# Row halves, column quarters and running sums in PSUM in a hybrid convolution, RWKV-7 and mixture-of-experts layer

**Profiler page.** One profiled execution on the slowest core, in us unless ns is written; L12 is line 12 of the kernel. 1 busy time (PEld: TensorE's weight loads), 2 busy tenths in 40 slices (PEclk: granted clock), 3 DMA queues, 4 the chain that ended last, 5 costly groups with the idle time before them and its releaser, 6 DMA issues.

```text
span 1259.7 us, 15273 instructions
## 1 busy us (share of the span) xinstructions
PE 1175.4 (93%) x6048; PEld 556.2 (44%) x6048; DVE 413.3 (33%) x940; ACT 209.0 (17%) x457; POOL 89.1 (7%) x118
## 2 busy tenths in 40 slices
PE   4999999999999999999999999989999999999996
PEld 2886887784533333333323333333433333333332
DVE  0598768755432121212121221212121221212123
ACT  2411333332311111010101011111101011111102
POOL 2002543330000000000000000000000000000001
PEclk9999999999999999999999999999999999999999
DMA  9910363309899999999999999999999999999994
GB/s 360 354 49 16 156 268 134 135 6 383 309 408 430 433 429 430 428 431 430 430 430 436 429 430 431 432 414 425 428 431 435 431 433 427 428 432 433 424 426 187
DMA packets 34762, 452.15 MB, mean 359 GB/s; under 512 B 4488, under 2 KB 5016, under 8 KB 13736
## 3 DMA queue, kind: packets, MB, share of 16 engines
q1 hardware_dynamic: 33936, 450.78, 85.2%
q0 software_dynamic: 480, 0.80, 0.2%
q10 hardware_dynamic: 312, 0.11, 0.0%
HBM read 450.37 MB, written 1.31 MB: 359 GB/s over the span
## 4 chain that ended last, share of the span: by engine, by line
PE 54%; DMA 40%; DVE 3%; issue 1%; SPq 0%; ACT 0%; DVEq 0%; ACTq 0%
DMA ring<-in_w_gu 39%; PE bank L539 24%; PE bank L573 5%; PE bank L656 4%; PE bank L872 2%; DMA ring<-in_ada_w 2%; PE bank L758 2%; PE bank L768 1%; PE bank L506 1%; PE bank L496 1%; PE bank L666 1%; PE bank L767 1%; PE bank L651 1%; PE bank L707 1%; PE bank L526 1%
## 5 line engine op out<-in xcount | busy, mean ns | idle before, releaser
L539 PE MATMUL bank<-ring,front 128*64 128x512 f32 x2048 | 470.1, 615 | 37.1 <-DMA ring<-in_w_gu 37.1
L539 PEld LDWEIGHTS bank<-ring,front 128*64 128x64 f32 x2048 | 146.4, 141 | 358.5 <-issue 291.1
L1346 DVE TENSOR_SCALAR front<-bank 128x512 f32<-128x512 f32 x32 | 22.1, 692 | 516.2 <-PE bank L539 516.2
L573 PE MATMUL bank<-front 128*64 128x512 f32 x512 | 113.4, 595 | 8.1 <-ACT front L997 8.1
L573 PE MATMUL bank<-ring,front 128*64 128x512 f32 x512 | 113.4, 595 | 5.2 <-ACT front L997 5.2
L989 ACT ACTIVATE front<-front 128x512 f32<-128x512 f32 x32 | 20.1, 630 | 522.7 <-DVE front L1346 522.7
L1369 DVE COPY front<-bank 64x512 f32<-64x512 f32 x32 | 21.9, 683 | 165.0 <-PE bank L573 165.0
L1305 POOL TENSOR_TENSOR front<-front 128x512 f32<-128x512 f32 x4 | 5.4, 1377 | 929.0 <-DVE front L1338 929.0
L573 PEld LDWEIGHTS bank<-front 128*64 128x64 f32 x512 | 35.3, 137 | 75.9 <-issue 64.0
L573 PEld LDWEIGHTS bank<-ring,front 128*64 128x64 f32 x512 | 36.4, 137 | 71.9 <-issue 71.4
L506 PE MATMUL bank<-front 128*128 128x512 f32 x136 | 62.9, 605 | 0.9 <-DVE front L1369 0.9
(11 more groups left out here) (259 smaller groups left out, 1047.8 us busy)
## 6 DMA issues: line engine op xcount, KB each, us to landing
ring<-in_w_gu SPq DMA_DIRECT2D x54, 4096.0 KB
ring<-in_w_down SPq DMA_DIRECT2D x32, 2048.0 KB, 20.2
front<-in_w_down SPq DMA_DIRECT2D x32, 2048.0 KB, 19.7
ring<-in_w_gu SPq DMA_DIRECT2D x18, 2048.0 KB
ring<-in_ada_w SPq DMA_DIRECT2D x24, 1024.0 KB, 10.5
ring<-in_w_in SPq DMA_DIRECT2D x5, 2048.0 KB, 20.0
ring<-in_w_out SPq DMA_DIRECT2D x1, 4096.0 KB, 13.3
ring<-in_w_gu SPq DMA_DIRECT2D x4, 1024.0 KB
```

The costliest lines, as they stand in the source:

```text
L539: last = pe.matmul(ps[r][64 * hf:64 * hf + 64, :], xT[:, k, S * q:S * q + S], wgu[:, k, r * F + hf * 512:r * F + hf * 512 + 512], start=Fa ...
L573: last = pe.matmul(ps[2][64 * c:64 * c + 64, :], actT[:, m, 64 * hf:64 * hf + 64], wdn[q][hf][:, m, c * 512:(c + 1) * 512], start=(k == 0) ...
L1346: v.tensor_scalar(glu, ps[0], 7.0, None, ALU.min).then_inc(s["glu_ready"], 1)
```

**Timings so far.**

| what | value |
|---|---|
| median of 3 runs | 1261.44 us (1258.94 to 1263.35) |
| the profiled execution: its own time | 1261.47 us |
| its span in the profile | 1259.7 us |
| TensorE (PE) busy | 1175.4 us (93%) |
| VectorE (DVE) busy | 413.3 us (33%) |
| ScalarE (ACT) busy | 209.0 us (17%) |
| GpSimd (POOL) busy | 89.1 us (7%) |
| moved by DMA | 452.15 MB, mean 359 GB/s |
| chain that ended last | PE 54%, DMA 40%, DVE 3% |

**Computes.**

```python
# decay and in-context rate of each direction d: low-rank factors of 64
w_raw = p['rw_w0'][d] + jnp.tanh(h @ p['rw_w1'][d]) @ p['rw_w2'][d]
a = jax.nn.sigmoid((p['rw_a0'][d] + (h @ p['rw_a1'][d]) @ p['rw_a2'][d]).astype(f32)).reshape(shp)

# router
logits = (tok @ p['router_w'] + p['router_b']).astype(jnp.float32)
top_val, top_idx = lax.top_k(logits, TOP_K)
gate = jax.nn.softmax(top_val, axis=-1)

# end of the layer
x = x + gt2 * rms_norm(routed_ffn(h2, p), p['post_ffn_g'])
```

**Change tried.** The second low-rank factors lie without padding, direction 0 on partitions 0 to 63 and direction 1 on 64 to 127, and each product reads its own 64 rows. The router's products swap their operands: the router matrix is stationary, and the eight chunks go to four column quarters of the array; ScalarE copies the four partial results, and one more product sums and turns them. On VectorE the gates of both groups come behind the choices of both. At the end TensorE puts the running sums into PSUM by an identity product and the last outputs are added onto them there; VectorE multiplies from PSUM. The last gate's rows are written to DRAM by GpSimd's DMA queue ahead of the experts and read back, spread over the partitions, by SyncE's queue behind the last gate product. GpSimd's products, the spread by TensorE and its copies on ScalarE go.

```diff
-        w2p = view(r_L[:, 3072:4096], "p (d n) -> p d n", d=2)
-        a2p = view(r_L[:, 4096:5120], "p (d n) -> p d n", d=2)
+        w2, a2 = r_L[:, 3072:3584], r_L[:, 3584:4096]
...
-                sp.dma_start(w2p[64 * d:64 * d + 64, d, :], w2_in[d]).then_inc(s["in_lora2"], 16)
-                sp.dma_start(a2p[64 * d:64 * d + 64, d, :], a2_in[d]).then_inc(s["in_lora2"], 16)
+            sp.dma_start(w2, w2_in.rearrange("d l n -> (d l) n")).then_inc(s["in_lora2"], 16)
+            sp.dma_start(a2, a2_in.rearrange("d l n -> (d l) n")).then_inc(s["in_lora2"], 16)
...
+                sp.wait_ge(s["gu_used"], (N // S) * (E * KC))
+            with sp.Else():
+                sp.wait_ge(s["gu_used"], E * KC)
+            sp.wait_ge(s["mod_out"], 64)
+            for n in range(4):
+                sp.dma_start(gt2b[:, n, :], mod_rows[2 + n % 2, n // 2, 1].partition_broadcast(P)).then_inc(s["gt2b"], 16)
...
-        def combine(pe, number):
+        def combine(pe, number, on_sums=False):
...
                     pe.matmul(ps[4 + 2 * g + c], GT[:, g, :], outp[:, c * 512:(c + 1) * 512],
-                              start=True, stop=True).then_inc(s["combined"], 1)
+                              start=not on_sums, stop=True, skip_group_check=on_sums).then_inc(s["combined"], 1)
+
+        def put_sums(pe, n):
+
+            g, c = divmod(n, 2)
+            pe.matmul(ps[4 + n], ident, yacc[:, g, c * 512:(c + 1) * 512], start=True, stop=True)
...
                     pe.wait_ge(s["y_added"], n * 4 + 4)
-                    spread_to(pe, 1, 2, 1, (4, 5)).then_inc(s["gtb"], 1)
+                    put_sums(pe, 0)
...
+                    if last_pair:
+                        pe.wait_ge(s["glu_ready"], n * 2 + 2)
                     for g in range(G):
-                        last = pe.transpose(ps[6][:, g * P:(g + 1) * P], selg[:, g].rearrange("p q s -> p (q s)"), ident)
+                        last = pe.transpose(ps[0 if last_pair else 6][:, g * P:(g + 1) * P],
+                                            selg[:, g].rearrange("p q s -> p (q s)"), ident)
...
-                        pe.wait_ge(s["glu_ready"], n * 2 + 2)
-                        spread_to(pe, 1, 2, 0, (0, 7)).then_inc(s["gtb"], 1)
+                        for m in range(1, 4):
+                            put_sums(pe, m)
...
-                    w2 = w2p if kind == "w" else a2p
-                    last = pe.matmul(out[:, 0:N], w2[:, d, q * P:(q + 1) * P], mids[:, "wa".index(kind), :],
+                    rows = slice(LORA * d, LORA * d + LORA)
+                    second = w2 if kind == "w" else a2
+                    last = pe.matmul(out[:, 0:N], second[rows, q * P:(q + 1) * P], mids[rows, "wa".index(kind), :],
                                      start=True, stop=True)
...
-                    last = pe.matmul(ps[g][:, 0:E], h2T[:, c, g * T:(g + 1) * T], rw[:, c, :],
-                                     start=(c == 0), stop=(c == KC - 1))
+                    j = c % 4
+                    last = pe.matmul(ps[g][E * j:E * j + E, 0:T], rw[:, c, :], h2T[:, c, g * T:(g + 1) * T],
+                                     start=(c < 4), stop=(c >= 4), skip_group_check=True)
                 last.then_inc(s["logits"], 1)
+
+            def sum_logits(g):
+
+                pe.wait_ge(s["part_ev"], g + 1)
+                pe.matmul(ps[g][:, T:T + E], partT[:, g, :], const[:, K_E2:K_E2 + E], start=True, stop=True)\
+                    .then_inc(s["logits"], 1)
...
             keep_clock(1)
+            sum_logits(0)
             turn_h2(1)
...
             logits(1)
+            sum_logits(1)
...
-                if q == 1 and last_pair:
-                    a.wait_ge(s["gtb"], turn * 2 + 3)
-                    for g in range(G):
-                        for c in range(2):
-                            a.activation(gt2s[g][:, c, :], ps[(0, 7, 4, 5)[2 * g + c]], ACT.Copy).then_inc(s["gt2b"], 1)
...
+            def take_part(g):
+
+                a.wait_ge(s["logits"], 2 * g + 1)
+                a.activation(partT[:, g, :], ps[g][:, 0:T], ACT.Copy).then_inc(s["part_ev"], 1)
+
+            take_part(0)
             a.activation(ssx[:, 2:3], ssx[:, 0:1], ACT.Exp)
             take_h2T(1)
+            take_part(1)
...
-                    a.wait_ge(s["y_sum"], n + 1)
-                    a.activation(junk[:, cols], yacc[:, g, cols], ACT.Square, accum_out=ssm[:, n:n + 1]).then_inc(s["mix_ss"], 1)
+                    a.wait_ge(s["mul1"], 4 + n + 1)
+                    a.activation(junk[:, cols], ps[4 + n], ACT.Square, accum_out=ssm[:, n:n + 1]).then_inc(s["mix_ss"], 1)
...
-            po.memset(r_L[:, 3072:5120], 0.0).then_inc(s["pool_zero"], 1)
...
+            po.wait_ge(s["mod"], 2)
+            for j in range(4):
+                po.dma_start(mod_rows[j], mod[32 * j:32 * j + G]).then_inc(s["mod_out"], 16)
...
-            po.wait_ge(s["gt2b"], 4)
-            for n in range(4):
-                g, cols = n // 2, slice(n % 2 * 512, n % 2 * 512 + 512)
-                po.wait_ge(s["y_sum"], n + 1)
-                po.tensor_tensor(scaled[:, g, cols], yacc[:, g, cols], gt2s[g][:, n % 2, :], ALU.mult).then_inc(s["mul1"], 1)
...
+            v.wait_ge(s["gt2b"], 64)
             for n in range(4):
                 g, cols = n // 2, slice(n % 2 * 512, n % 2 * 512 + 512)
                 v.wait_ge(s["combined"], number * 4 - 3 + n)
-                v.tensor_tensor(yacc[:, g, cols], yacc[:, g, cols], ps[4 + n], ALU.add).then_inc(s["y_sum"], 1)
+                v.tensor_tensor(scaled[:, g, cols], ps[4 + n], gt2b[:, n, :], ALU.mult).then_inc(s["mul1"], 1)
...
-                if g == 1:
-                    choose_bias(v, 0)
+            choose_bias(v, 0)
+            for g in range(G):
                 v.wait_ge(s["expm"], g + 1)
                 v.tensor_tensor(ex[:, g, :], ex[:, g, :], sel_m[:, g, :], ALU.mult).then_inc(s["v_step"], v_at.mark("exm"))
```

More of the change, by code:

```diff
@@ L113, in build @@
         top = [0]
+        mod_rows = nc.dram_tensor("mod_rows", (4, G, 2, 512), FP32).ap()
         def take(words):
@@ L229, in build @@
         h2T = hT
+        partT = view(r_kk[:, 512:768], "p (g t) -> p g t", g=G)
         scaled = h2
@@ L245, in build @@
         xT = view(r_V, "p (c s) -> p c s", c=KC)
-        gt2s = [view(a, "p (c n) -> p c n", c=2) for a in (r_r, r_V)]
+        gt2b = view(ring[:, 0:2048], "p (n d) -> p n d", n=4)
         glu, lin = r_r[:, 0:512], r_r[:, 512:1024]
@@ L283, in build @@
             silu_sig silu rs_x xn xT_tr ada0_acc mod0 mod0_tr modT hT_a hT_v l2_mm pre scan a_sig pool_zero in_mask il_id
-            kv_mm kk_raw kk_sq kk_mm kk_sqrt kk ex kdb prep_s prep s0_in rsum m_mm m_ev bt_mm bt_ev il ltn
+            kv_mm kk_raw kk_sq kk_mm kk_sqrt kk ex kdb prep_s prep s0_in rsum part_ev m_mm m_ev bt_mm bt_ev il ltn
             yx_ev p_mm p_ev e_mm w_mm w_ev sa_mm sa_ev y_mm o_ev st_mm st_ev ada_acc mod_t mod conv
@@ L289, in build @@
             lin_ready sig_done act_tmp act_ready act_tr actT_ready dn_used outp_ready gt_tr gt_ready
-            lsum bsel_ready selg_ready combined y_added shifted x1_ss sel_half fin v_step a_step po_step gtb_ev y_sum gt2b""".split()
+            lsum bsel_ready selg_ready combined y_added shifted x1_ss sel_half fin v_step a_step po_step gtb_ev mod_out gt2b""".split()
         assert len(set(names)) == len(names)
@@ L361, in _ @@
             sp.dma_start(chan, chan_in).then_inc(s["in_chan"], 16)
-            for d in range(2):
-                if d == 0:
-                    sp.wait_ge(s["pool_zero"], 1)
-                sp.dma_start(w2p[64 * d:64 * d + 64, d, :], w2_in[d]).then_inc(s["in_lora2"], 16)
-                sp.dma_start(a2p[64 * d:64 * d + 64, d, :], a2_in[d]).then_inc(s["in_lora2"], 16)
+            sp.dma_start(w2, w2_in.rearrange("d l n -> (d l) n")).then_inc(s["in_lora2"], 16)
+            sp.dma_start(a2, a2_in.rearrange("d l n -> (d l) n")).then_inc(s["in_lora2"], 16)
             sp.dma_start(g2, g2_in).then_inc(s["in_lora2"], 16)
@@ L413, in _ @@
             load_gu(sp, 0, 1)
-            sp.wait_ge(s["logits"], G)
+            sp.wait_ge(s["logits"], 2 * G)
             load_dn(sp, 1, 1, 1)
@@ L479, in _ @@
             sp.wait_ge(s["stored"], 96)
-        def spread_to(pe, b, j0, g, banks):
-            for c in range(2):
[L485 to L489, removed]
         def gather(pe, number):
@@ L575, in pe_pair @@
                     last.then_inc(s["dn_used"], 1)
-            if last_pair:
-                pe.wait_ge(s["gt2b"], turn * 4 + 4)
         @block.tensor
@@ L639, in _ @@
                 elif kind in "wa":
-                    pe.wait_ge(s["in_lora2"], 80)
+                    pe.wait_ge(s["in_lora2"], 48)
                     pe.wait_ge(s["a_sig"], 3)
-                    w2 = w2p if kind == "w" else a2p
-                    last = pe.matmul(out[:, 0:N], w2[:, d, q * P:(q + 1) * P], mids[:, "wa".index(kind), :],
+                    rows = slice(LORA * d, LORA * d + LORA)
```

(17 more changed lines are left out.)

**Estimate beforehand.** TensorE was taken to bound the kernel near 50 us, a DMA-paced weight stream from the experts on. Low-rank 2.5, router 0 and end 1.5 made 4.0 us off 1261.44: 1257.4 us, between 1255.0 and 1260.6.

**Effect.** Change in run time: -0.4%.

The changed kernel takes 1254.62 us, the median of 14 runs (1252.08 to 1258.48). Fourteen runs of the kernel before, beside them, have a median of 1259.20 us (1255.86 to 1267.28). The ratio is 0.996 with an interval of 0.9946 to 0.9974: 0.26% to 0.54% faster. The three runs from which the time before was first told are among the fourteen; their median of 1261.44 us lies 2.2 us above that of all.

A forecast was written before the change was run, and what follows sets the result against it.

The forecast's parts named there:

- The starting value: Time of the kernel before, from which the forecast took 4.0 us: 1261.44 us, the median of three runs.
- Low-rank factors: Sixteen low-rank products over row halves: 3.9 us instead of 7.14, 3.2 us less, of which 2.5 us were counted.
- VectorE's taps: Convolution taps filling VectorE through the projections may set part of the pace; 2.5 us counted instead of 3.2.
- Router: Logits before the experts: eight products in quarters, perhaps 0.7 us instead of 1.80; net zero, within 0.5 us.
- copy, summing product and handovers: At the router: ScalarE's copy, a summing product and two handovers take about as much as the quarters save.
- The feared 0.5 us for the gates behind both choices: Before expert 0, which waits for both gates: a cost of 0.5 us, part of the slower case, chance 0.04.
- End: Behind the last expert: about 2.1 us won by VectorE, about 0.6 us lost on TensorE; net 1.5 us.
- Three sums put into PSUM by TensorE: At the end: 0.92 us each, keeping TensorE busy about 0.6 us past the transposing of the activations.
- GpSimd's four products: At the end, from 1249.71 to 1255.11: reading PSUM at once, VectorE would finish about 2.1 us earlier.
- The broadcast rows: Rows fetched for the end: some 12 us to land; several us late in the slower case, chance 0.04.

**Why the time came out below the range.**

The kernel before takes 1259.20 us (median of 14 runs), the changed one 1254.62 us, ratio 0.996 (0.9946 to 0.9974). Main cause of the 4.6 us between the medians (3.3 to 6.8 us by the interval): less time in three stages on the chain that ended last, 2.47 us at the low-rank factors, 0.34 us at the router and 1.57 us behind the last expert, 4.4 us together by the traces. With the padded factors put back alone the kernel took 1256.50 us; with the old end put back alone 1256.19 us; the kernel before, timed beside these two, took 1258.62 us. The forecast was 1257.4 us, between 1255.0 and 1260.6.

**The starting value: the step that failed.** The forecast took 4.0 us off 1261.44 us, the median of three runs from 1258.94 to 1263.35. Fourteen runs gave 1259.20 us, and 23 further runs 1258.62 us. The same 4.0 us off 1259.20 give 1255.2 us, 0.6 us from what was measured. The measured 4.4 us off 1261.44 would still have given 1257.0 us. The range allowed 2.4 us below the forecast, hardly more than the 2.2 us by which the starting value alone was off. So the lower bound, 1255.0, lay 0.4 us above the result. The change itself was sized at 0.3%; it measured 0.4% (0.26% to 0.54%). The spread behind the starting value goes with TensorE's granted clock: of the 23 runs of the kernel before, the seven with a mean clock of 0.983 or less took 1260.14 to 1263.22 us, the fourteen at 0.985 or 0.986 took 1255.78 to 1259.51 us.

**Low-rank factors, forecast 2.5 us: 2.47 us, though the terms were off.** The forecast put sixteen products at 3.9 us by eight others over row halves (1.93 us) so that 3.2 us would be saved, and gave 0.7 us of it back because ScalarE might keep up only in part and VectorE's taps might set part of the pace. Measured:

```profile
43.52 4.48 PE L643 MATMUL bank<-front 64*128 64x256 f32 x32 [0.57 <-ACT front L1055]
44.22 3.02 ACT L1057 ACTIVATE front<-bank,front 128x256 f32<-128x256 f32 x8 [0.85 <-PE bank L643]
...
47.92 2.24 PEld L656 LDWEIGHTS bank<-front,ring 128*128 128x128 f32 x11 [0.33 <-ACT front L1059]
```

These are timeline rows of the changed kernel. The products took 4.48 us, 2.66 less and not 3.2. The limit was ScalarE: in the trace the products start 0.22 us apart up to 46.0 us, but 0.36 us apart from 46.2 us on, which is the step at which ScalarE begins one bank after the other (eight in 3.02 us). It works on until 50.16 us, and the first projection waits 0.33 us for it to free a bank. On that limit the Trainium skill says in TensorEngine Tiling (Array Packing), section Performance Considerations: "Tiling speeds up TensorE but not PSUM evacuation". The trace agrees, with the products' step of 0.36 us and the 0.33 us that TensorE waits for ScalarE. The projections took 0.20 us more than before, which leaves 2.47. So less was saved than forecast (2.66 for 3.2) and less was given back (0.20 for 0.7), and that the two errors cancel is luck. VectorE took none of it back: the head sums came 59.92 us behind the first low-rank product instead of 62.39, and the recurrence behind them took 218.76 us for 218.79, so all of it was passed on.

**Router, forecast zero within 0.5 us: 0.34 us.** The term that was too large is the price of copy, summing product and handovers, put at about the 1.1 us that the quarters save. The products fell from 1.80 to 0.69 us as forecast, and of 1.11 us 0.34 were left, so the rest costs 0.77. The chain of the changed kernel shows it, the copy on ScalarE and the summing product, with 0.07 us of handovers:

```profile
322.91 0.28 ACT front L1178
...
323.24 0.42 PE bank L904 x2
```

The feared 0.5 us for the gates behind both choices did not come: with the old products and the new order the stage took 6.66 us, with both old 6.65.

**End, forecast 1.5 us: 1.57 us, by another way than forecast.** Three sums put into PSUM by TensorE did delay its transposes, by 0.41 us: 0.56 us from VectorE's last activation (1230.98 + 1.05) to 1232.59, where it was 0.15 before; 0.6 us were forecast. From the last combining products to the end of the span there are 9.99 us (1251.4 - 1241.41) instead of 11.96, so 1.97 us were won against 2.1 forecast. The forecast looked for them in GpSimd's four products, which VectorE would no longer follow when it reads PSUM at once. They are not there: the first addition to the residual starts 4.5 us behind the start of the last combining products in both kernels (1247.74 to 1252.25, 1241.41 to 1245.91). The gain, 1.93 of the 1.97 us, lies in VectorE's first two additions. In the timeline of the kernel before:

```profile
1252.25 1.75 DVE L1753 SCALAR_TENSOR_TENSOR front<-front 128x512 f32<-128x512 f32 x1
...
1253.98 1.68 DVE L1753 SCALAR_TENSOR_TENSOR front<-front 128x512 f32<-128x512 f32 x1
```

They took 1.75 and 1.68 us while GpSimd multiplied; with the old end put back alone they took 1.75 and 1.68 us again. Without GpSimd they take 0.75 and 0.74 us, and before, too, the last two, behind GpSimd's end at 1255.11, took 1.42 us together. These two began when the second was done (1255.66) and not when GpSimd was. So the size came near for a reason that the forecast did not have. The Trainium skill, SBUF — State Buffer, section SBUF: two separate sides, calls the port pair of VectorE and GpSimd an exclusive lock, held for a whole instruction, which a VectorE operation with two SBUF inputs needs too when GpSimd's operation reads SBUF. The trace agrees with the 1.75 us of such an addition beside GpSimd. The broadcast rows left from 1229.08 us on and took 5.8 us to land by their median and 7.3 at most, well ahead of 1242.61 where they are first used.

**What is left.** The profiled pair differs by 8.3 us, of which 3.9 lie at the start and in the experts. The change also drops a memset by GpSimd at the start. With it put back alone the kernel took 1254.05 us (median of 6), so the lead at the start is no visible part of the measured gain, although that kernel's profiled execution reached the first low-rank product at 46.55 us instead of 43.52. The 1.7 us of the expert stream were not isolated: the kernel before took 888.20 us there, the changed one and four variants of it 885.30 to 887.37 us. In that stream the granted clock fell to 0.50 in eleven stretches in the trace before and in eight after (nine in each variant). That this makes up the difference is possible and not shown; nor is it shown that the change has no share in it.

**What to carry to other kernels.**

Before a forecast of a few tenths of a per cent, ask how well the starting value is known: here three runs were 2.2 us off, and the spread of the runs before belongs in the range, beside the doubt about the change. Cut two profiles at the same places: here the low-rank and router stages repeated to 0.03 us wherever their code was the same, while the spans of single executions carry differences that the change didn't make. Where products become cheaper by halves or quarters of the array, look at once at the engine that empties their banks, and at a short end section for operations of VectorE that stretch while GpSimd works.

**What the runs showed of the hardware.**

TensorE's granted clock around 25 to 35 us differed from execution to execution: it stayed at 1.00 in the changed kernel's profile and fell to 0.50 in that of the kernel before and in the ones with the padding and with the memset put back. The execution with the old router products, which has no memset, read 0.59 from 25 to 28 us:

```profile
25.00:28.00 3.00, 1.98 (x12) 0.25 (x16) 0.00 (x0) 0.00 (x0) 0.00 (x0) 0.59 1.01 418
```

Ahead of the fall TensorE pauses between the modulation weights that it waits for; in the execution with the old end it worked from 20 to 31 us without a pause and kept the full clock, and in the changed kernel's it kept it with pauses (1.06 us busy of the 3 us from 25 on, against 1.72 in the kernel before, where it fell). Four products of that stage take 1.94 us at the low level (line 598 of the kernel before) and 1.06 us at the full one, and the first low-rank product came between 42.93 and 46.55 us. No run settles why an execution falls and another does not.
